# Attention with unnormalised shares as the stationary operand, a span table issued one unit sooner, and eight modulation tiles moved

## The chip, the cores and the metric

The kernel runs on 8 cores of one Trainium2 chip. Every core computes 128 of the 1024 output rows, from its own copy of the inputs, and no core talks to another. A time is the device time of one execution in microseconds (us), that of the slowest core. The engines are TensorE (PE), VectorE (DVE), ScalarE (ACT), GpSimd (POOL) and SyncE (SP); SP and POOL issue the transfers. A weight load of TensorE (PEld) overlaps its matmuls.

## What is computed

Two layers, float32 throughout. The first layer is a gated linear recurrence over the sequence with an MLP, the second is attention over a window of 128 keys with shared keys and values, and an MLP. Each sub-layer has an RMS norm and a shift, a scale and a gate that depend on a conditioning vector. Cut to what matters here:

```python
sh1, sc1, g1, sh2, sc2, g2 = jnp.split(c_act @ ada_w[l] + ada_b[l], 6, axis=-1)   # "modulation"
...
q = (h @ w_q + b_q).reshape(B, nc, CHUNK, SW_KV_HEADS, SW_GROUP, SW_HEAD_DIM)
s = jnp.einsum('bnqhgd,bnkhd->bhgnqk', q, k_band) * (SW_HEAD_DIM ** -0.5)
s = jnp.where(valid[:, None, :], s, -jnp.inf)
p = jax.nn.softmax(jnp.concatenate([s, sink], axis=-1), axis=-1)[..., :-1]
o = jnp.einsum('bhgnqk,bnkhd->bnqhgd', p, v_band).reshape(B, T, D_MODEL)
y = o @ w_o
x = x + g1 * y
```

There are 16 query heads of 64 numbers, 4 key heads, and 192 keys for the 128 queries of a core.

## The kernel before

**Weights.** All weights come in 184 units of 128x1024 (512 KB), in the order of `PARTS`: gates and values of the recurrence in two halves (`f0`, `i0`, `f1`, `i1`), its queries and output gates (`q`, `g`), its output (`out`), the first MLP (`w1`, `w2`), keys and values (`kv`), attention queries (`sq`), attention output (`so`) and the second MLP (`m1`, `m2`). A unit passes through three queues, each in the order of the units: SP loads it into a slot of `raw` (L444), ACT copies it to `w_hi` in the matmul's reduced format (L543, `hi_upto`), DVE subtracts that from it for `w_lo` (L884, `lo_upto`). The product of an activation (also split in two) and a weight is then three matmuls. `w_hi` and `w_lo` have five slots (`SPLIT`), so the copy of unit u waits until TensorE is done with unit u - 5. The last twelve units are loaded ahead into memory that is free by then (`last_units`, L454), once all modulation tiles are used.

**Modulation.** The vectors of the modulation come from 112 tiles of 128x1024. POOL issues their loads (L506), DVE multiplies each with the conditioning vector and sums (L891, 1.2 us a tile). A load waits until the tile before it in the same slot is used. There are 6 slots up to tile `ADA_BEFORE` (three of them are slots of `raw`, lent until the queries), and 3 behind it. The table in lines 53 and 54 says how many tiles DVE does at each place: in the gates, in the value phases (`ADA_VALUES`, eight places, once for each half `g`), in the second MLP product of layer one (`ADA_W2`) and in the attention queries (`ADA_Q1`).

**Spans.** At the start of the recurrence's queries, ScalarE converts a table `spans_raw` of 128x1472 to `spans` (L688); TensorE starts the stage when that is done. SP issues the table's load (L480) at unit `q` + 5, behind the load of unit `q` + 4, which waits for modulation tiles in the slot that was lent. The table itself waits for `kt_done`, since it lies where the recurrence's arguments lay.

**Attention.** The four key heads are taken as four quarters a of four query heads each. A quarter is: scores on TensorE (`att_scores`); maxima and a subtraction on DVE (`maxima`); exponentials on ACT (`exps`, L818); sums and inverse sums on DVE (`sums`); the multiplication of the 4x192 shares of every query by the inverse sum on POOL (L522); turning the shares, so that keys lie on partitions, on TensorE (`att_turn`), copied out by ACT (`turned`, L823, L824); the product with the values (`att_out`), for which the values are the stationary operand and the turned shares move, so that it comes out as heads by queries; and its split in two by ACT and DVE (`heads_hi` L828, `heads_lo` L1242). The output product `wide("so", ...)` takes these. On ACT the order is exponentials 0, then for each a: exponentials a + 1, copy of the turned a, high part a.

Of the kernel before, what the change touches and what calls it, by code (L numbers as in the profile page):

```python
# [17 lines left out]
P = 128  # L18
# [3 lines left out]
KT = D // P  # L22
TILES = T // P
HALO = 64
# [15 lines left out]
KEYS = OWN  # L40
# [13 lines left out]
    ((0, 3, 2), (12, 8, 3)), (1, 3, 3, 3, 4, 4, 4, 3), (0,) * KT, (3, 3, 2, 2, 2, 2, 0, 0), (2, 2))  # L54
# [84 lines left out]
def build(nc, xT, weights, ada, cbc_in, cols, consts_in, spans_in, masks_in, fin_in, out):  # L139
# [3 lines left out]
    with ctx:  # L143
# [102 lines left out]
        xt = in_zone("xt", 26, [P, D])  # L246
        o_hl1 = in_zone("o_hl1", 0, [P, KT, 2, P], f32r)
# [48 lines left out]
        as_ready, as_step, sm_step, as_exp, as_norm = (sem(n) for n in ("as_ready", "as_step", "sm_step", "as_exp", "as_norm"))  # L296
# [135 lines left out]
        def _(eng):  # L432
# [37 lines left out]
            for u in range(4, FIRST_EXTRA):  # L470
# [16 lines left out]
        def _(eng):  # L487
# [43 lines left out]
        def _(eng):  # L531
# [269 lines left out]
            for gq in range(2):  # L801
# [29 lines left out]
            hi_upto(PARTS["so"] + 2)  # L831
            exps(0)
            for a in range(4):
                if a < 3:
                    exps(a + 1)
                turned(a)
                heads_hi(a)
# [38 lines left out]
        def _(eng):  # L876
# [363 lines left out]
            def heads_lo(a):  # L1240
                eng.wait_ge(oh_done, a + 1)
                eng.tensor_tensor(o_hl1[:, 2 * a:2 * a + 2, 1, :], heads4(bank[6 + a % 2][:, 0:2 * P], P),  # L1242
                                  o_hl1[:, 2 * a:2 * a + 2, 0, :].bitcast(f32), ALU.subtract).then_inc(ol_done, 1)

            maxima(0)
            for a in range(4):
                if a < 3:
                    maxima(a + 1)
                sums(a)
                if a < 3:  # L1250
                    lo_upto(PARTS["so"] + a)
            for a in range(3):
                heads_lo(a)
# [51 lines left out]
        def _(eng):  # L1305
# [339 lines left out]
            def att_turn(a):  # L1645
                eng.wait_ge(as_norm, a + 1)
# [8 lines left out]
            def att_out(a):  # L1655
# [5 lines left out]
                for half in range(2):  # L1661
# [170 lines left out]
```

## Time and profile before

| | us |
|---|---|
| median of 3 runs (769.87 to 788.24) | 770.93 |
| the profiled execution | 778.56 |
| its span, on the slowest core (core 2) | 776.7 |
| its other cores | 755.9 to 772.3 |
| busy on core 2: PE, DVE, ACT, POOL | 661.1, 575.8, 405.7, 68.7 |
| moved by DMA | 166.5 MB, mean 214 GB/s |

All times below are of the profiled execution, in us from the start of core 2's span. Of the stages that the change touches, the value phases lie at about 122 to 163 and 226 to 273, the recurrence's queries begin at 284.5, the second MLP product runs from about 499 to 571, the attention queries from 595 to 609, the attention from there to 649, and the output product from 649 to 660.5. A row of a timeline is the start, the duration, engine, line, operation and operands, and in brackets how long the engine stood before it and what released it.

### The profile page before, as it was taken

The numbers are of one execution on the slowest core, as the hardware profiler recorded it, in microseconds if no ns is written. First come the engines' busy times: TensorE is split into PE (matmuls) and PEld (weight loads), VectorE is DVE, ScalarE is ACT, GpSimd is POOL, SyncE is SP. The second block draws the span as 40 slices with busy tenths as digits, with TensorE's granted clock in tenths as the row PEclk, the third lists the DMA queues.
The fourth block names the chain that finished last, engine by engine and source line by source line (L and its number), as shares of the span: only waits on it lengthen the run. The fifth ranks groups of instructions, "written<-read, shape, count | busy, mean of one in ns | idle before, by whom it ended". The sixth has DMA issues, their size and how long they took to land.

```text
span 776.7 us, 9583 instructions; the slowest of 8 cores (755.9 to 776.7 us)
## 1 busy us (share of the span) xinstructions
PE 661.1 (85%) x3520; PEld 565.6 (73%) x3520; DVE 575.8 (74%) x914; ACT 405.7 (52%) x602; POOL 68.7 (9%) x116
## 2 busy tenths in 40 slices
PE   3179688999999959887877999999969658699995
PEld 1068556788777859886777999999958447488784
DVE  1798259767888545696668899988867565799795
ACT  4564662133561248621555666654545645688772
POOL 0000002313213200000000000011100130000000
PEclk9679899999999989997978999999988769799998
DMA  8987065979759865340125577899983593599820
GB/s 256 331 277 242 14 212 172 322 279 328 247 168 306 321 229 168 131 133 32 29 70 160 162 221 234 226 295 331 325 320 109 152 387 89 177 326 359 292 115 27
DMA packets 45486, 166.50 MB, mean 214 GB/s; under 512 B 4944, under 2 KB 5072, under 8 KB 45440
## 3 DMA queue, kind: packets, MB, share of 16 engines
q1 hardware_dynamic: 31280, 114.24, 44.7%
q0 software_dynamic: 14160, 51.65, 20.2%
q8 instruction: 28, 0.46, 0.3%
q14 instruction: 18, 0.15, 0.1%
HBM read 165.35 MB, written 0.52 MB: 214 GB/s over the span
## 4 chain that ended last, share of the span: by engine, by line
PE 49%; issue 19%; DVE 15%; DMA 10%; ACT 4%; POOL 1%; SPq 1%; ACTq 0%; DVEq 0%; POOLq 0%
PE bank L1307 48%; DMA raw<-in_weights 6%; DMA ada_raw<-in_ada 4%; DVE w_lo L884 3%; DVE e_b L1028 2%; DVE ada_raw L891 1%; DMA spans_raw<-in_spans 1%; ACT w_hi L543 1%; POOL p_b L522 1%; DVE bank L992 1%; SPq L458 1%; DVE a_own L1062 1%; DVE xn L1145 0%; DVE lf_ring L988 0%; DVE hl L1141 0%
## 5 line engine op out<-in xcount | busy, mean ns | idle before, releaser
L884 DVE TENSOR_TENSOR w_lo<-raw,w_hi 128x1024 fp32r<-128x1024 f32 x176 | 211.3, 1220 | 49.5 <-ACT w_hi L543 47.2
L1307 PE MATMUL bank<-w_hi,h 128*128 128x512 f32 x640 | 205.9, 403 | 19.9 <-DVE h L428 16.0
L543 ACT ACTIVATE w_hi<-raw 128x1024 fp32r<-128x1024 f32 x176 | 184.3, 1056 | 52.0 <-PE bank L1307 25.9
L1307 PEld LDWEIGHTS bank<-w_hi,h 128*128 128x128 f32 x640 | 121.7, 193 | 49.6 <-issue 20.5
L1307 PE MATMUL bank<-w_lo,h 128*128 128x512 f32 x320 | 127.3, 398 | 0.0
L1307 PE MATMUL bank<-hl,w_hi 128*128 128x384 f32 x288 | 89.4, 380 | 9.2 <-DVE hl L1141 9.2
L891 DVE CUSTOM_DVE_ANT_0 ada_raw<-ada_raw,cact 128x1024 f32<-128x1024 f32 x60 | 72.1, 1222 | 17.5 <-DMA ada_raw<-in_ada 16.8
L1307 PE MATMUL bank<-hl,w_lo 128*128 128x192 f32 x288 | 74.7, 259 | 0.0
L1307 PE MATMUL bank<-hid,w_hi 128*128 128x384 f32 x256 | 72.9, 359 | 0.0
L1307 PEld LDWEIGHTS bank<-w_lo,h 128*128 128x128 f32 x320 | 61.5, 192 | 13.8
L1307 PEld LDWEIGHTS bank<-hl,w_hi 128*128 128x128 f32 x288 | 56.7, 197 | 11.2 <-issue 9.8
L1307 PE MATMUL bank<-hid,w_lo 128*128 128x192 f32 x256 | 64.1, 250 | 0.0
L506 POOL DMA_DIRECT2D ada_raw<-in_ada x57 | 30.8, 540 | 349.4 <-DVE ada_sum L891 349.4
L1307 PEld LDWEIGHTS bank<-hl,w_lo 128*128 128x128 f32 x288 | 58.1, 202 | 0.0
L658 ACT ACTIVATE t_b<-bank 128x192 f32<-128x192 f32 x68 | 22.5, 331 | 62.2 <-PE bank L1307 62.2
L891 DVE CUSTOM_DVE_ANT_0 raw<-raw,cact 128x1024 f32<-128x1024 f32 x39 | 46.6, 1222 | 7.4 <-DMA raw<-in_ada 7.2
L1307 PE MATMUL bank<-h,w_hi 128*128 128x384 f32 x128 | 40.8, 382 | 11.8 <-ACT spans L688 8.9
L1307 PEld LDWEIGHTS bank<-hid,w_lo 128*128 128x128 f32 x256 | 48.9, 191 | 0.0
L1307 PEld LDWEIGHTS bank<-hid,w_hi 128*128 128x128 f32 x256 | 48.1, 188 | 0.0
L647 ACT ACTIVATE v_ring<-bank 128x512 f32<-128x512 f32 x12 | 7.2, 597 | 65.1 <-PE bank L1307 65.1
L1307 PE MATMUL bank<-w_hi,hid 128*128 128x512 f32 x128 | 39.8, 392 | 1.5 <-DVE w_lo L884 1.5
L1307 PEld LDWEIGHTS bank<-h,w_hi 128*128 128x128 f32 x128 | 25.8, 201 | 13.0 <-issue 9.1
(236 smaller groups left out, 1043.5 us busy)
## 6 DMA issues: line engine op xcount, KB each, us to landing
raw<-in_weights SPq DMA_DIRECT2D x176, 512.0 KB, 5.7
ada_raw<-in_ada POOLq DMA_DIRECT2D x57, 512.0 KB, 7.7
raw<-in_ada POOLq DMA_DIRECT2D x39, 512.0 KB, 7.2
x_all<-in_xT SPq DMA_DIRECT2D x8, 512.0 KB, 10.4
ada_h<-in_ada SPq DMA_DIRECT2D x8, 512.0 KB, 18.1
raw_h<-in_weights SPq DMA_DIRECT2D x1, 2560.0 KB, 9.6
ada_raw<-in_ada SPq DMA_DIRECT2D x3, 512.0 KB, 17.8
ada_raw<-in_weights SPq DMA_DIRECT2D x1, 1536.0 KB, 13.0
```

The costliest lines, as they stand in the source:

```text
L458: eng.dma_start(x_all[:, k, :], xT[k]).then_inc(x_in[k], 16)
L506: eng.dma_start(ada_place(t), ada[t]).then_inc(ada_in[ada_slot(t)], 16)
L522: eng.tensor_tensor(p_b[:, m, :], p_b[:, m, :], stat[:, 7, m].rearrange("p (s o) -> p s o", o=1) .broadcast_to([P, 4, KEYS]), ALU.mult).th ...
L543: eng.activation(w_hi[:, v % SPLIT, :], raw_place(v), ACT.Copy).then_inc(hi_done, 1)
L647: eng.activation(value_tile(n, gc), value_bank(g, n), ACT.Copy).then_inc(v_done, 1)
L658: eng.activation(t_b[:, i % 2, :], product_bank(i)[:, OWN:2 * OWN], ACT.Copy).then_inc(pa_t, 1)
L884: eng.tensor_tensor(w_lo[:, v % SPLIT, :], raw_place(v), w_hi[:, v % SPLIT, :].bitcast(f32), ALU.subtract).then_inc(lo_done, 1)
L891: eng.tensor_tensor_reduce(out=ada_place(a), in0=ada_place(a), in1=cact[:, 0, :], scale=1.0, scalar=0.0, op0=ALU.mult, op1=ALU.add, accum_ ...
L992: eng.tensor_tensor(gate_bank(g, n), gate_bank(g, n), f, ALU.subtract).then_inc(lnk_done, 1)
L1028: ins = eng.tensor_tensor(spans4[:, :, :, side, :], spans4[:, :, :, side, :], src[:, :, :, side, :], ALU.mult)
L1062: eng.copy_predicated(a_own[:, m, :], mask_own(j).rearrange("p (o n) -> p o n", o=1) .broadcast_to([P, 4, P]), heads4(bank[so % 4], P)).th ...
L1307: return eng.matmul(o, a, b, start=start, stop=stop, skip_group_check=loose)
```

## The change

The shares are no longer normalised before they are turned: the turn waits for the exponentials. In the product with the values, the turned shares are the stationary operand and the values move, so that it comes out as queries by heads (128x64 for each head). There a DVE operation (`normalised`) multiplies the rows of queries by the inverse sums, TensorE turns the result back (`rows_turn`, two turns for a quarter), and the splits read that. POOL has no part in it. The order of the pieces on ACT, DVE and PE is written anew, and four of the output product's weight units are copied and split before the maxima begin. The load of the span table is issued one unit sooner. The table of the modulation tiles gets four more in each value phase, four fewer in the second MLP product, and none in the attention queries; `ADA_BEFORE` goes from 94 to 102.

```diff
 ADA_GATES, ADA_VALUES, ADA_QUERIES, ADA_W2, ADA_Q1 = (
-    ((0, 3, 2), (12, 8, 3)), (1, 3, 3, 3, 4, 4, 4, 3), (0,) * KT, (3, 3, 2, 2, 2, 2, 0, 0), (2, 2))
+    ((0, 3, 2), (12, 8, 3)), (2, 4, 4, 4, 4, 4, 4, 3), (0,) * KT, (3, 3, 2, 2, 0, 0, 0, 0), (0, 0))
...
-                if u == PARTS["q"] + SPLIT:
+                if u == PARTS["q"] + RAW_EARLY:
                     wait(eng, kt_done, GROUPS * (TILES - 1))
                     eng.dma_start(spans_raw[:, :], spans_in).then_inc(tables_in, 16)
...
-            eng.wait_ge(a_zero, 2)
-            for a in range(4):
-                m = slice(4 * a, 4 * a + 4)
-                eng.wait_ge(sm_step, 3 * a + 3)
-                eng.tensor_tensor(p_b[:, m, :], p_b[:, m, :], stat[:, 7, m].rearrange("p (s o) -> p s o", o=1)
-                                  .broadcast_to([P, 4, KEYS]), ALU.mult).then_inc(as_norm, 1)
...
                     hi_upto(PARTS["sq"] + KT - 1)
                     gate_row(0)
+                    hi_upto(PARTS["so"] + 3)
+            for gq in range(2):
                 eng.wait_ge(qt_ready, gq + 1)
...
             def heads_hi(a):
-                eng.wait_ge(pv_ready, a + 1)
-                eng.activation(o_hl1[:, 2 * a:2 * a + 2, 0, :], heads4(bank[6 + a % 2][:, 0:2 * P], P), ACT.Copy)\
+                eng.wait_ge(ot_ready, a + 1)
+                eng.activation(o_hl1[:, 2 * a:2 * a + 2, 0, :], heads4(bank[6 + a % 2][:, 2 * P:4 * P], P), ACT.Copy)\
                    .then_inc(oh_done, 1)
...
+            def normalised(a):
+
+                eng.wait_ge(pv_ready, a + 1)
+                eng.wait_ge(sm_step, 3 * a + 3)
+                of_tile = lambda ap: ap.rearrange("p (j h n) -> p j h n", j=2, h=2)
+                eng.tensor_tensor(of_tile(o_rows[:, a, :]), of_tile(bank[6 + a % 2][:, 0:2 * P]),
+                                  stat[:, 7, 4 * a:4 * a + 4].rearrange("p (h j o) -> p j h o", h=2, o=1)
+                                  .broadcast_to([P, 2, 2, HALO]), ALU.mult).then_inc(on1_done, 1)
...
+            lo_upto(PARTS["so"] + 3)
             maxima(0)
-            for a in range(4):
-                if a < 3:
-                    maxima(a + 1)
-                sums(a)
-                if a < 3:
-                    lo_upto(PARTS["so"] + a)
-            for a in range(3):
-                heads_lo(a)
+            maxima(1)
+            sums(0)
+            maxima(2)
+            sums(1)
+            maxima(3)
+            normalised(0)
+            sums(2)
+            normalised(1)
+            heads_lo(0)
+            sums(3)
+            normalised(2)
+            heads_lo(1)
+            normalised(3)
+            heads_lo(2)
...
             def att_turn(a):
-                eng.wait_ge(as_norm, a + 1)
+                eng.wait_ge(as_exp, a + 1)
...
-                        mm(o, va[:, 0, hd:hd + HALO], pT0[:, s, :], True, False)
-                        ins = mm(o, va[:, 1, hd:hd + HALO], pT1[:, s, :], False, True)
+                        mm(o, pT0[:, s, :], va[:, 0, hd:hd + HALO], True, False)
+                        ins = mm(o, pT1[:, s, :], va[:, 1, hd:hd + HALO], False, True)
...
+            def rows_turn(a):
+                eng.wait_ge(on1_done, a + 1)
+                for jj in range(2):
+                    ins = turn(bank[6 + a % 2][:, (2 + jj) * P:(3 + jj) * P], o_rows[:, a, jj * P:(jj + 1) * P])
+                ins.then_inc(ot_ready, 1)
 
             for a in range(3):
                 att_scores(a)
-            for a in range(4):
+            att_turn(0)
+            att_scores(3)
+            att_out(0)
+            att_turn(1)
+            att_out(1)
+            rows_turn(0)
+            for a in (2, 3):
                 att_turn(a)
-                if a == 0:
-                    att_scores(3)
                 att_out(a)
+                rows_turn(a - 1)
```

The last `rows_turn(3)` stands behind the first unit of the output product.

Three places, as the instructions are queued. First SP's queue around the span table, before; `raw` is a weight unit's slot, and the brackets name the semaphores waited for:

```order
L476 DMA stage_66<-in_masks 128x1472 [waits h_ready]
L444 DMA raw<-in_weights 128x1024 [waits lo_done] x12
L444 DMA raw<-in_weights 128x1024 [waits ada_done]
L480 DMA spans_raw_71<-in_spans 128x1472 [waits kt_done]
L444 DMA raw<-in_weights 128x1024 [waits ada_done] x2
```

The same place of the changed kernel:

```order
L478 DMA stage_66<-in_masks 128x1472 [waits h_ready]
L446 DMA raw<-in_weights 128x1024 [waits lo_done] x12
L482 DMA spans_raw_71<-in_spans 128x1472 [waits kt_done]
L446 DMA raw<-in_weights 128x1024 [waits ada_done] x3
L446 DMA raw<-in_weights 128x1024 [waits lo_done] x100
```

The table's load now stands ahead of all three weight loads that wait for modulation tiles. Second, ACT's queue in the attention, before, from the second quarter's exponentials on; `p_b` are the shares, `pT0` and `pT1` the turned shares, `o_hl1` the parts for the output product:

```order
L818 ACTIVATE p_b_97<-p_b_97,stat 128x192 [waits as_step]
L818 ACTIVATE p_b_97<-p_b_97,stat 128x192 x3
L819 ACTIVATE stat<-stat 128x4
L823 ACTIVATE pT0_98<-bank4_5 128x512 [waits pt_ready]
L824 ACTIVATE pT1_99<-bank4_5 64x512
L828 ACTIVATE o_hl1_107<-bank6_7 128x2x128 [waits pv_ready]
L818 ACTIVATE p_b_97<-p_b_97,stat 128x192 [waits as_step]
L818 ACTIVATE p_b_97<-p_b_97,stat 128x192 x3
L819 ACTIVATE stat<-stat 128x4
L823 ACTIVATE pT0_98<-bank4_5 128x512 [waits pt_ready]
```

And of the changed kernel, from the third quarter's exponentials on:

```order
L815 ACTIVATE p_b_97<-p_b_97,stat 128x192 [waits as_step]
L815 ACTIVATE p_b_97<-p_b_97,stat 128x192 x3
L816 ACTIVATE stat<-stat 128x4
L820 ACTIVATE pT0_98<-bank4_5 128x512 [waits pt_ready]
L821 ACTIVATE pT1_99<-bank4_5 64x512
L815 ACTIVATE p_b_97<-p_b_97,stat 128x192 [waits as_step]
L815 ACTIVATE p_b_97<-p_b_97,stat 128x192 x3
L816 ACTIVATE stat<-stat 128x4
L825 ACTIVATE o_hl1_108<-bank6_7 128x2x128 [waits ot_ready]
L820 ACTIVATE pT0_98<-bank4_5 128x512 [waits pt_ready]
```

The third and fourth quarters' exponentials no longer stand behind the copy of a product (`o_hl1`), but behind the copies of turned shares alone. Third, PE's queue where the last quarter ends and the output product begins, before; the moving operand is named first, the stationary one second:

```order
L1307 MATMUL bank6_7<-pT0_98,va_94 64x128
L1307 MATMUL bank6_7<-pT1_99,va_94 64x128
L1307 MATMUL bank0_1<-w_hi,o_hl1_107 128x512 [waits ol_done,lo_done,as_step]
L1307 MATMUL bank0_1<-w_hi,o_hl1_107 128x512
L1307 MATMUL bank0_1<-w_lo,o_hl1_107 128x512
```

And of the changed kernel:

```order
L1326 MATMUL bank6_7<-va_94,pT0_98 128x64
L1326 MATMUL bank6_7<-va_94,pT1_99 128x64
L1599 MATMUL bank6_7<-consts,o_rows_107 128x128 [waits on1_done]
L1599 MATMUL bank6_7<-consts,o_rows_107 128x128
L1326 MATMUL bank0_1<-w_hi,o_hl1_108 128x512 [waits ol_done,lo_done,as_step]
L1326 MATMUL bank0_1<-w_hi,o_hl1_108 128x512
L1326 MATMUL bank0_1<-w_lo,o_hl1_108 128x512
L1326 MATMUL bank0_1<-w_hi,o_hl1_108 128x512 x2
L1326 MATMUL bank0_1<-w_lo,o_hl1_108 128x512
L1599 MATMUL bank6_7<-consts,o_rows_107 128x128 [waits on1_done]
```

The operands of the values' product are exchanged; the turns of the third quarter's rows stand behind it, and those of the fourth within the output product.

## Rows read from the trace of the kernel before

**Rows 1.** The cores: span of each, and mean granted TensorE clock

```profile
core 1: 770.1 us, clock 0.933
core 2: 776.7 us, clock 0.920
core 3: 755.9 us, clock 0.938
```

**Rows 2.** Busy time by stretch: length, busy us (and instructions) by engine, granted clock, DMA

```profile
core 2: us, PE busy (x) PEld busy (x) DVE busy (x) ACT busy (x) POOL busy (x), PEclk, DMA share, GB/s
...
230.00:270.00 40.00, 40.00 (x197) 32.31 (x197) 28.73 (x51) 6.06 (x9) 12.37 (x23) 1.00 0.98 327
540.00:560.00 20.00, 20.00 (x143) 20.00 (x142) 17.45 (x25) 9.82 (x13) 3.17 (x6) 1.00 0.99 333
...
609.00:650.00 41.00, 23.22 (x139) 18.81 (x138) 21.20 (x49) 18.89 (x46) 10.76 (x7) 0.67 0.66 236
```

**Rows 3.** Timeline of DVE at the ends of the two value phases

```profile
164.29 1.23 DVE L884 TENSOR_TENSOR w_lo<-raw,w_hi 128x1024 fp32r<-128x1024 f32 x1 [6.51 <-ACT w_hi L543]
...
263.42 1.23 DVE L891 CUSTOM_DVE_ANT_0 ada_raw<-ada_raw,cact 128x1024 f32<-128x1024 f32 x1 [0.67 <-DMA ada_raw<-in_ada]
...
270.08 1.23 DVE L884 TENSOR_TENSOR w_lo<-raw,w_hi 128x1024 fp32r<-128x1024 f32 x1 [5.43 <-ACT w_hi L543]
```

**Rows 4.** Timelines of ACT, SP's queue and PE at the span table

```profile
247.52 0.69 ACT L620 ACTIVATE kt_b<-bank,vecs 128x512 f32<-128x512 f32 x1 [1.03 <-PE bank L1307]
...
275.59 0.43 SPq L480 DMA_DIRECT2D spans_raw<-in_spans  x1
...
282.82 1.43 ACT L688 ACTIVATE spans<-spans_raw 128x1472 fp32r<-128x1472 f32 x1 [5.52 <-DMA spans_raw<-in_spans]
...
284.51 0.66 PE L1307 MATMUL bank<-h,w_hi 128*128 128x384 f32 x1 [8.88 <-ACT spans L688]
...
288.28 1.52 PE L1307 MATMUL bank<-spans,lf_split 128*128 128x512 f32 x6
```

**Rows 5.** Timelines of PE, ACT and DVE at the end of the second MLP product

```profile
570.78 2.46 PE L1307 MATMUL bank<-sq,consts 128*128 128x192 f32 x14
...
572.39 1.06 ACT L543 ACTIVATE w_hi<-raw 128x1024 fp32r<-128x1024 f32 x1 [1.26 <-DMA raw<-in_weights]
573.36 0.31 ACT L658 ACTIVATE t_b<-bank 128x192 f32<-128x192 f32 x1
...
574.63 0.35 DVE L1016 TENSOR_TENSOR y_b<-bank,t_b 128x192 f32<-128x192 f32 x1
```

**Rows 6.** Timelines of PE and DVE at the first scores

```profile
613.01 2.93 PE L1307 MATMUL bank<-kTa,qT 64*128 64x192 f32 x16 [1.28 <-ACT qT L811]
...
616.93 1.23 DVE L891 CUSTOM_DVE_ANT_0 ada_raw<-ada_raw,cact 128x1024 f32<-128x1024 f32 x1 [6.74 <-DMA ada_raw<-in_ada]
```

**Rows 7.** Timelines of all engines in the attention (x16 is one quarter's product)

```profile
620.67 1.01 DVE L1217 SCALAR_TENSOR_TENSOR p_b<-bank,consts 128x384 f32<-128x384 f32 x2
...
620.79 1.49 ACT L818 ACTIVATE p_b<-p_b,stat 128x192 f32<-128x192 f32 x4 [3.74 <-DVE stat L1228]
...
626.90 1.97 PE L1580 MATMUL bank<-consts,p_b 128*128 128x128 f32 x8 [5.80 <-POOL p_b L522]
628.80 1.65 PE L1307 MATMUL bank<-kTa,qT 64*128 64x192 f32 x8
...
628.90 0.60 ACT L823 ACTIVATE pT<-bank 128x512 f32<-128x512 f32 x1 [4.15 <-PE bank L1580]
...
632.79 1.09 PE L1580 MATMUL bank<-consts,p_b 128*128 128x128 f32 x8
635.76 2.88 PE L1307 MATMUL bank<-pT,va 128*64 128x128 f32 x16 [1.88 <-ACT pT L824]
...
636.23 2.36 POOL L522 TENSOR_TENSOR p_b<-p_b,stat 128x768 f32<-128x768 f32 x1 [4.62 <-DVE stat L1238]
...
647.72 1.58 PE L1307 MATMUL bank<-pT,va 128*64 128x128 f32 x16 [1.16 <-ACT pT L824]
649.23 0.74 PE L1307 MATMUL bank<-w_hi,o_hl 128*128 128x512 f32 x2
```

**Rows 8.** Timeline of PE: pieces with 128 stationary and 128 moving columns

```profile
266.45 1.05 PE L1307 MATMUL bank<-v_ring,kt_b 128*128 128x128 f32 x8
```

More of the change, by code:

```diff
@@ L295, in build @@
         q_ready, q_out, qt_ready, qt_done = (sem(n) for n in ("q_ready", "q_out", "qt_ready", "qt_done"))
[L296 removed]
+        as_ready, as_step, sm_step, as_exp, ot_ready, on1_done = (
+            sem(n) for n in ("as_ready", "as_step", "sm_step", "as_exp", "ot_ready", "on1_done"))
         pt_ready, pt_done, pv_ready, oh_done, ol_done = (
@@ L826, in heads_hi @@
             def heads_hi(a):
-                eng.wait_ge(pv_ready, a + 1)
-                eng.activation(o_hl1[:, 2 * a:2 * a + 2, 0, :], heads4(bank[6 + a % 2][:, 0:2 * P], P), ACT.Copy)\
+                eng.wait_ge(ot_ready, a + 1)
+                eng.activation(o_hl1[:, 2 * a:2 * a + 2, 0, :], heads4(bank[6 + a % 2][:, 2 * P:4 * P], P), ACT.Copy)\
                    .then_inc(oh_done, 1)
-            hi_upto(PARTS["so"] + 2)
+            hi_upto(PARTS["so"] + 4)
             exps(0)
-            for a in range(4):
-                if a < 3:
-                    exps(a + 1)
-                turned(a)
-                heads_hi(a)
+            exps(1)
+            turned(0)
+            exps(2)
+            turned(1)
+            exps(3)
+            heads_hi(0)
+            turned(2)
+            heads_hi(1)
+            turned(3)
+            heads_hi(2)
+            heads_hi(3)
             u0 = PARTS["so"]
@@ L1660, in att_out, with wide @@
                 wait(eng, ol_done, a - 1)
-                for half in range(2):
-                    for jj in range(2):
-                        j = 2 * a + jj
-                        hd = (2 * (j // 4) + half) * HALO
-                        o = bank[6 + a % 2][HALO * half:HALO * half + HALO, jj * P:(jj + 1) * P]
+                for jj in range(2):
+                    for half in range(2):
+                        hd = (2 * ((2 * a + jj) // 4) + half) * HALO
+                        at = jj * P + half * HALO
+                        o = bank[6 + a % 2][:, at:at + HALO]
                         s = 4 * a + 2 * half + jj
-                        mm(o, va[:, 0, hd:hd + HALO], pT0[:, s, :], True, False)
-                        ins = mm(o, va[:, 1, hd:hd + HALO], pT1[:, s, :], False, True)
+                        mm(o, pT0[:, s, :], va[:, 0, hd:hd + HALO], True, False)
+                        ins = mm(o, pT1[:, s, :], va[:, 1, hd:hd + HALO], False, True)
                 ins.then_inc(pv_ready, 1)
+            def rows_turn(a):
+                eng.wait_ge(on1_done, a + 1)
+                for jj in range(2):
+                    ins = turn(bank[6 + a % 2][:, (2 + jj) * P:(3 + jj) * P], o_rows[:, a, jj * P:(jj + 1) * P])
+                ins.then_inc(ot_ready, 1)
             for a in range(3):
                 att_scores(a)
-            for a in range(4):
+            att_turn(0)
[5 more added lines that the diff above has]
+            for a in (2, 3):
                 att_turn(a)
-                if a == 0:
-                    att_scores(3)
                 att_out(a)
-            def wide(part, n, lhs, ready, between=None):
+                rows_turn(a - 1)
+            def wide(part, n, lhs, ready, between=None, at=BATCH):
                 for b in range(n):
                     u = PARTS[part] + b
-                    if between and b == BATCH:
+                    if between and b == at:
                         between()
```

7 lines of the change are left out of this document (4 added, 3 removed).

## The prediction, made before the changed kernel was run

> **What bounds the kernel now.** I read the spans of the cores first, then the busy time by stretch, then the timelines at the four places that the change touches. The profiled execution takes 778.56 us, of which 776.7 are the span of core 2 and 1.9 lie around it; core 3 needs 755.9 [rows 1]. All cores do the same work, so what core 2 loses against core 3 is waiting. In the long products TensorE is busy without a gap, at full clock, while the DMA share is 0.98 and 0.99: value phase and second MLP product leave neither room [rows 2]. In the attention stretch, 609 to 650, TensorE is busy 23 of 41 us at a granted clock of 0.67 [rows 2]: a chain of short steps, handed from engine to engine, sets the time there. A stall ahead of a product delays everything behind it, so time taken off such a chain reaches the end unless something else is late.
>
> **Spans one unit sooner.** The span table is issued at 275.59 and keeps ScalarE waiting 5.52 us, from 277.30 to 282.82; TensorE stands 8.88 us and starts the queries at 284.51 [rows 4]. It is late because SyncE issues it behind a weight load that waits for modulation tiles. In the new order only the key arguments hold it back; the last of these ends at about 248.2 [rows 4]. A transfer of 0.75 MB that then lands before 277.3 takes the whole wait away: ScalarE converts at 277.3 (1.43 us), TensorE starts at about 278.9. **5.6 us** saved; nothing else waits there, unless VectorE is late (next part).
>
> **Eight modulation tiles moved.** Four go to each value phase, four leave the second MLP product, four leave the queries. A tile is 0.52 MB, 1.6 us at the 327 GB/s of the value phase, and 1.2 us of VectorE. The value phases can hide it: VectorE stands 6.51 us before its weight split at 164.29 and 5.43 us before that at 270.08 [rows 3]. Four tiles cost 4 x 1.6 = 6.4 us there. In the first phase that fills the gap. In the second the last tile before the gap comes at 263.42; with 6.4 us and 2.3 us for the span table at that rate, it comes at 272.1 and ends at 273.3. The three splits (3.5 us) and three more tiles (3.5 us) behind that, the same 1.2 us each, end at 280.3. TensorE wants VectorE's low parts of the gates after the first query tile, which took 284.51 to 288.28 [rows 4], so from 278.9 at 282.7: 2.4 us left. I cost this at **nothing**. Without that cover it costs what VectorE is late, and the queries are late next; POOL's clearing of the score tiles moves behind the last of these tiles and has some 50 us to spare.
>
> What it gives back. At the end of the second MLP product the squares, which TensorE runs behind its last product, begin at 570.78, so ScalarE could have taken the result at 571.0. It took it at 573.36, behind weight copies that waited for their transfers (572.39), and VectorE's sum started at 574.63, behind a split [rows 5]. With seven fewer tile transfers in the second half of that product (four moved, three fetched ahead) the weights come in time: 2.4 + 0.8 = **3.2 us**. In the queries VectorE waits 6.74 us for a tile whose slot was freed only after the one before, and ends it at 618.2; the scores of the first quarter are ready at 614.5, half of the 2.93 us after 613.01 [rows 6]. That is 3.7 us, counted in the next sum.
>
> **Attention.** A quarter is four heads. Gone is POOL's multiplication (2.36 us, with TensorE's turn behind it [rows 7]) from the chain of every quarter; the turn now waits for the exponentials alone. New is a multiplication of 128x256 by VectorE behind the product, two turns, and ScalarE's copy behind those. That is no shorter path for one quarter; but exponentials now stand ahead of the waits on ScalarE, and TensorE starts the next quarter's turn right behind an output. Durations, slow and fast clock: turn 1.97 and 1.09; product 2.88 and 1.58; scores 1.65 slow; exponentials 1.7; copy of the turned 1.1; VectorE's maxima 2.4 [rows 7, 8]. ScalarE has four weight copies of 1.06 us [rows 5] ahead of the second query copy, 4.2 us, but can begin them while TensorE is still at the queries' product, where it stood idle before. So I set the scores' start back by 0.1 only.
>
> The product with the operands exchanged is in no row. Bounds: the old 16 pieces at 1.58 (fewer columns move, nothing hidden is lost), and 16 pieces with 128 stationary columns and 128 moving ones, 8 of which took 1.05 us [rows 8]: 2.10. I take 2.0, nearer the row with the same stationary size. The Trainium skill (TensorE: Matmul & The Clock Gate, LDWEIGHTS) speaks against the exchange: a load costs by the stationary's columns, here 128 for 64. By its formula 16 loads take 1.7 instead of 0.85 us.
>
> The chain, in us of core 2: scores 614.6; maxima 617.0; exponentials 618.7; turn, slow, 620.7; scores of the last quarter 622.4; product, slow, 625.2. I expect the fast clock from there, since TensorE has no gap from 618.9 on; before, in the same state, it came after some 5 us of such work. Then, for the second quarter, turn 626.3, copy 627.4, product 629.4, turn of the rows 629.7. Third and fourth add 1.1 + 1.1 + 2.0 + 0.3 = 4.5 each: 638.7. Ten handoffs of 0.06: 639.3 for the start of the output product, which was 649.23 [rows 7]. Less 0.3 for the last rows' turn inside that product: **9.6 us**, with the 3.7. VectorE and ScalarE have room in this: per quarter VectorE has its maxima of 2.4 us and short pieces (an estimate of 2), ScalarE 1.7 + 1.1 and one copy of half a us, of 4.5 us, and most of their work is done by then. The output product then has four of its units ready; it has no wait for weights ahead of it.
>
> **Sum.** 5.6 + 3.2 + 9.6 = 18.4: core 2 from 776.7 to 758.3, the execution from 778.56 to 760.2. This execution is 7.6 us above the median of the runs, 770.93, which is nearer to core 1 (770.1 [rows 1]); there the tile wait is absent and its attention span shrinks by 6, with 5.8 for the spans and 2.6 for the product: 14.4, so 756.5. I take **757.5 us**, between them. Of the move's own bounds: a core with no transfer wait, like core 3, gains only about 6; I forecast 753 to 762 for the likeliest case.
>
> **Rivals.**
> - *The slow clock stays through attention.* For: the stretch has 0.67 now, and ScalarE's copies leave gaps of 1.1 us in each quarter. Against: 1.58 us products appear between gaps of 1.2 us [rows 7]. All slow, each of the three last quarters costs 1.97 + 1.1 + 2.9 + 0.5 = 6.5 instead of 4.5: 6 us more, 763.5. The Trainium skill (TensorE: Matmul & The Clock Gate, PE-mode transpose) says that transposes do not count as activity for the clock, and turns are half the work here; it is this rival that the rule supports.
> - *The moved tiles spill.* For: 327 GB/s is all that this phase has shown, and a core with less of a gap than 5.4 us exists if waits differ between cores. One us of bandwidth loss in four tiles each way makes VectorE late by 4 to 6: 762.
> - *More is freed.* For: 13 of the 20.8 us between cores 2 and 3 are lost behind the queries' start; if all the transfer waits after 500 us vanish in all cores, and the product costs 1.58: 4 to 6 us more, 752.
> - *The other side: no cover at all.* If the slowest core's value phases hide none of the moved transfers, the price is 8 x 1.6 + 2.3 for the table = 15.1 us against 14.4 gained: 771.6, slower than before. It decides once VectorE's gaps of 6.5 and 5.4 us [rows 3] are gone, that is, with transfers at under half the rate seen. Little speaks for it.
>
> **How the numbers follow.** Forecast 0.55; slow clock 0.15; spill 0.12; more freed 0.14; no cover 0.04. The range of 8 in 10 takes the forecast's 753 to 762, the slow clock's and the spill's 763.5 and 762 with 2.5 us of room above, and the better part of the fourth case: 751 to 766. A measurement of this kernel can tell about 2% from no change: faster means below 755.5. All of "more freed" and a third of the forecast lie there: 0.34. Slower by over 2%, above 786, needs more than any case: 0.02. The rest, 0.64, is within 2%.
>
> **What would show each step.** ScalarE's conversion of the spans follows its key copies without a wait, TensorE's 8.9 us gap is about 3.3. VectorE's wait before the splits near 164 and 270 is below 1 us, TensorE has no new gap at the first gates or queries. No weight copy waits for a transfer in the last tile of the second MLP product. Maxima begin right at the scores; from them to the output product it takes about 24.7 us instead of 30.9, with products of 1.6 to 2.1 us. I am wrong if that stretch stays above 29, if the splits' lateness shows up as a wait of TensorE, or if the query stage is entered no sooner.

## The result, and the profile after

| | before | changed |
|---|---|---|
| median of the executions (us) | 770.93 (the three shown ahead of the prediction) | 761.67 (761.34 to 762.96) |
| profiled execution; its span, on core 2 | 778.56; 776.7 | 762.96; 760.9 |
| ratio of undisturbed executions, 95% interval | | 0.9884 (0.9867 to 0.9900) |

In some executions of most kernels here the cores of one die or of both show a lower granted clock and take longer; the ratios, and the medians given with the experiments, are of the other executions, called undisturbed.

The change takes 1.2% off, about 9 us. The direction was forecast and the time lies inside the range, but the median was put at 757.5, that is 13.4 us less than before: a third of the forecast gain did not come. The change stays within the 2% that the prediction took as its bound for no change.

The cores of the changed kernel's profiled execution, to be read against [rows 1]:

```profile
core 0: 753.8 us, clock 0.940
core 1: 760.0 us, clock 0.929
core 2: 760.9 us, clock 0.925
core 3: 757.3 us, clock 0.931
...
core 6: 750.8 us, clock 0.942
```

Cores 1 to 3 are the slowest and have the lowest mean clock. Core 3, the fastest before, takes 1.4 us longer now. To see why, I cut each core's span at the same five events of its timeline (us; the first five columns are lengths of stretches):

| core | TensorE's gap ahead of the recurrence's queries | squares behind the second MLP product to next product | first scores to first maxima | maxima to output product | output product to end | span |
|---|---|---|---|---|---|---|
| before, 2 | 8.88 | 10.31 | 5.28 | 30.94 | 127.5 | 776.7 |
| before, 3 | 6.75 | 7.40 | 1.54 | 27.60 | 127.0 | 755.9 |
| changed, 2 | 3.24 | 7.41 | 0.96 | 30.09 | 129.0 | 760.9 |
| changed, 3 | 3.24 | 7.41 | 0.96 | 31.85 | 127.5 | 757.3 |
| changed, 0 | 3.24 | 7.40 | 0.96 | 24.94 | 128.3 | 753.8 |

Three columns do on all eight cores what the prediction said. The fourth does it on five cores (24.94 to 24.96), and on cores 1 (31.85), 2 and 3 it does not. ACT and PE of core 2 at the span table, answering to [rows 4]:

```profile
275.83 0.41 ACT L660 ACTIVATE kT<-bank 128x256 f32<-128x256 f32 x1
276.10 1.45 ACT L683 ACTIVATE spans<-spans_raw 128x1472 fp32r<-128x1472 f32 x1
```

```profile
272.65 1.91 PE L1471 MATMUL bank<-consts,k 128*128 128x128 f32 x16
277.81 0.66 PE L1326 MATMUL bank<-h,w_hi 128*128 128x384 f32 x1 [3.24 <-ACT spans L683]
```

The conversion has no bracket: the table was there. DVE's splits behind the value phases on core 2, answering to [rows 3]:

```profile
163.23 1.23 DVE L887 TENSOR_TENSOR w_lo<-raw,w_hi 128x1024 fp32r<-128x1024 f32 x1 [1.12 <-ACT w_hi L538]
...
272.25 3.49 DVE L887 TENSOR_TENSOR w_lo<-raw,w_hi 128x1024 fp32r<-128x1024 f32 x3
...
279.10 0.76 DVE L1079 TENSOR_TENSOR lf_split<-lf,lf_split 128x256 fp32r<-128x256 f32 x2
```

The waits of 6.51 and 5.43 us are 1.12 and none: the gaps took the eight tiles. The low parts of the gates are done at 279.86, and the first query tile keeps TensorE busy until 281.6, where the product that needs them begins without a wait. So they were in time. Now the attention, PE's timeline of core 3, where [rows 7] show core 2 before. The change of shape is in the operands: `va,pT 128*128 128x64` has the turned shares stationary and 64 columns of values moving.

```profile
599.13 0.92 PE L1326 MATMUL bank<-kTa,qT 64*128 64x192 f32 x8 [0.56 <-DVE p_b L1220]
602.11 1.97 PE L1599 MATMUL bank<-consts,p_b 128*128 128x128 f32 x8 [2.06 <-ACT stat L816]
604.00 1.65 PE L1326 MATMUL bank<-kTa,qT 64*128 64x192 f32 x8
605.59 3.67 PE L1326 MATMUL bank<-va,pT 128*128 128x64 f32 x16
609.05 1.91 PE L1599 MATMUL bank<-consts,p_b 128*128 128x128 f32 x8
612.13 3.67 PE L1326 MATMUL bank<-va,pT 128*128 128x64 f32 x16 [1.16 <-ACT pT L821]
...
626.06 3.67 PE L1326 MATMUL bank<-va,pT 128*128 128x64 f32 x16 [1.16 <-ACT pT L821]
629.52 0.63 PE L1599 MATMUL bank<-consts,o_rows 128*128 128x128 f32 x2
629.81 1.20 PE L1326 MATMUL bank<-w_hi,o_hl 128*128 128x512 f32 x2
```

and the same for core 0, from its third quarter on:

```profile
616.37 2.05 PE L1326 MATMUL bank<-va,pT 128*128 128x64 f32 x16 [1.16 <-ACT pT L821]
618.22 0.64 PE L1599 MATMUL bank<-consts,o_rows 128*128 128x128 f32 x2
618.64 1.91 PE L1599 MATMUL bank<-consts,p_b 128*128 128x128 f32 x8
621.72 3.67 PE L1326 MATMUL bank<-va,pT 128*128 128x64 f32 x16 [1.16 <-ACT pT L821]
```

A product of a quarter takes 2.0 us at 2.4 GHz and 3.67 at 1.2. On core 3 all four are slow. On core 0, and on the four other cores with 24.9 us, the first three are fast, and the fourth is slow. The granted clock of core 3 by stretches of 5 us (columns as in [rows 2]) says the same:

```profile
600.00:605.00 5.00, 2.94 (x16) 2.40 (x16) 4.79 (x14) 3.73 (x12) 0.00 (x0) 0.65 0.97 292
605.00:610.00 5.00, 5.00 (x27) 4.49 (x24) 4.73 (x14) 1.99 (x6) 0.00 (x0) 0.50 0.99 326
610.00:615.00 5.00, 3.84 (x19) 3.35 (x17) 1.62 (x6) 2.55 (x7) 0.00 (x0) 0.50 0.97 344
615.00:620.00 5.00, 3.84 (x19) 3.28 (x18) 2.05 (x5) 1.46 (x3) 0.00 (x0) 0.50 0.96 339
620.00:625.00 5.00, 4.90 (x23) 4.33 (x23) 0.85 (x2) 0.45 (x2) 0.00 (x0) 0.50 0.11 45
625.00:630.00 5.00, 3.94 (x19) 3.94 (x20) 0.23 (x1) 1.01 (x2) 0.00 (x0) 0.50 0.00 0
```

TensorE is busy all of 605 to 610 by the profile, and the clock stays at 0.50. So the rival "the slow clock stays through attention" came, on three cores of eight, and the slowest core sets the time.

### The profile page after: what moved, and what is told of

Same layout as the page of the kernel before. It is cut to its first block, busy times and chain, and to the rows that moved or that the text cites. A ratio compares the mean times of both kernels' runs of the same rounds, so it can differ in the third digit from the quotient of the medians.

```text
span 760.9 us, 9602 instructions; the slowest of 8 cores (750.8 to 760.9 us)
## 1 busy us (share of the span) xinstructions
PE 665.0 (87%) x3528; PEld 567.5 (75%) x3528; DVE 577.4 (76%) x918; ACT 404.3 (53%) x602; POOL 60.2 (8%) x112
## 4 chain that ended last, share of the span: by engine, by line
PE 47%; issue 32%; DVE 11%; DMA 4%; ACT 4%; SPq 1%; POOL 1%; DVEq 0%; POOLq 0%; ACTq 0%
PE bank L1326 47%; DMA raw<-in_weights 3%; DVE w_lo L887 2%; DVE e_b L1031 2%; DMA ada_raw<-in_ada 1%; DVE ada_raw L894 1%; DVE bank L995 1%; DVE a_own L1065 1%; SPq L460 1%; DVE lf_ring L991 0%; ACT w_hi L538 0%; ACT L603 0%; DVE x_all L948 0%; DVE ada_h L894 0%; DVE a_halo L1071 0%
## 5 line engine op out<-in xcount | busy, mean ns | idle before, releaser
L894 DVE CUSTOM_DVE_ANT_0 ada_raw<-ada_raw,cact 128x1024 f32<-128x1024 f32 x57 | 68.8, 1222 | 17.0 <-DMA ada_raw<-in_ada 16.9
L1326 PEld LDWEIGHTS bank<-w_lo,h 128*128 128x128 f32 x320 | 61.2, 191 | 13.7
L894 DVE CUSTOM_DVE_ANT_0 raw<-raw,cact 128x1024 f32<-128x1024 f32 x42 | 50.8, 1223 | 7.9 <-DMA raw<-in_ada 7.6
L653 ACT ACTIVATE t_b<-bank 128x192 f32<-128x192 f32 x68 | 22.4, 329 | 62.0 <-PE bank L1326 61.9
L508 POOL DMA_DIRECT2D ada_raw<-in_ada x54 | 29.2, 540 | 287.6 <-DVE ada_sum L894 287.6
L1326 PE MATMUL bank<-h,w_lo 128*128 128x192 f32 x128 | 33.4, 261 | 0.0
## 6 DMA issues: line engine op xcount, KB each, us to landing
ada_raw<-in_ada SPq DMA_DIRECT2D x3, 512.0 KB, 18.4
```

The source lines that it names most:

```text
L508: eng.dma_start(ada_place(t), ada[t]).then_inc(ada_in[ada_slot(t)], 16)
L653: eng.activation(t_b[:, i % 2, :], product_bank(i)[:, OWN:2 * OWN], ACT.Copy).then_inc(pa_t, 1)
L894: eng.tensor_tensor_reduce(out=ada_place(a), in0=ada_place(a), in1=cact[:, 0, :], scale=1.0, scalar=0.0, op0=ALU.mult, op1=ALU.add, accum_ ...
L1326: return eng.matmul(o, a, b, start=start, stop=stop, skip_group_check=loose)
```

## The experiments

All ratios are against executions of the kernel before on the same chip, whose median was 771.6, 772.3 and 771.7 us in the three groups. Stretches by core are those of one profiled execution of each run.

### The parts one by one

**Spans alone** (the one line `u == PARTS["q"] + RAW_EARLY`).

> The kernel before with one edit, the span table issued one unit sooner. Forecast's step: TensorE's gap ahead of the recurrence's queries falls from 6.5 to 10.3 us to 3.3 on every core, all of it reaches the end: about 766, 5 us less than 770.9. Rival, it is given back: the tiles and weights behind it come no sooner, the stretch from the queries' start to the end of the second MLP product grows by the same 3 to 6 us on the slowest core, 770 to 771.

766.42 us, 0.9930 (0.9908 to 0.9953): 5.2 us off, the first alternative. The gap is 3.24 us on all cores. The slowest core (7) still has 10.15 us from the squares to the next product and 30.98 us in the attention.

**Tiles alone** (the table).

> The kernel before with the changed table of modulation tiles alone. Forecast's step: the value phases hide the eight tiles, no weight copy waits for its transfer at the end of the second MLP product (the stretch from the squares' start to the next product is 7.4 us on all cores instead of up to 10.3), and the maxima start 1 us behind the scores instead of up to 5.3: 767 to 768.5. Rival, the tiles spill: the queries' product starts later by 2 us or more and the time stays at 770 to 772.

764.28 us, 0.9903 (0.9875 to 0.9932): 7.3 us off, more than the 3 to 5 expected. All cores have 7.4 us behind the squares and 0.95 to 1.00 us from scores to maxima, as said. What I had not seen is that the tiles also bring the span table forward. The table stood behind a weight load that waits for modulation tiles, and these are now used earlier. The issue on SP and the conversion on ACT of core 5:

```profile
268.42 0.78 SPq L480 DMA_DIRECT2D spans_raw<-in_spans  x1
```

```profile
278.16 1.43 ACT L688 ACTIVATE spans<-spans_raw 128x1472 fp32r<-128x1472 f32 x1 [2.53 <-DMA spans_raw<-in_spans]
```

On the same core before it was issued at 276.52, and ScalarE waited 5.08 us for it. TensorE's gaps are 3.24 to 5.89 us here instead of 6.5 to 10.3. The two edits share part of their gain.

**Both, the attention as before.**

```diff
+    ((0, 3, 2), (12, 8, 3)), (2, 4, 4, 4, 4, 4, 4, 3), (0,) * KT, (3, 3, 2, 2, 0, 0, 0, 0), (0, 0))
...
+                if u == PARTS["q"] + RAW_EARLY:
```

> The kernel before with the changed table of tiles and the span table issued one unit sooner: the changed kernel without its attention. TensorE's gap ahead of the queries is 3.3 us, the maxima start 1 us behind the scores, and from there to the output product it takes 27.9 to 31.0 us. Theory, the attention gains nothing here, since its slowest cores keep the low clock: 759 to 762, as the changed kernel. Rival, the attention still gives 3 us or more of the changed kernel's 761.7: 765 or more.

760.82 us, 0.9861 (0.9829 to 0.9892), 11.4 us off. That is the whole gain of the change and, if anything, more; the intervals overlap. Its slowest core, 3 (762.1), took 30.98 us through the attention, the other seven 27.8 to 28.0. Within these intervals the new attention gives nothing to the time of this program.

**Attention alone** (the changed kernel with the old table of tiles and the old place of the span table).

> The changed kernel with the old table of tiles and the old place of the span table's load: the attention alone is changed. Forecast: from the maxima to the output product 24.7 us on every core, where it was 27.5 to 31.0, so about 764.5. Rival, the low clock stays on some cores: there it takes 31 to 32 us (products of 3.67 us), no less than before, and since the slowest core sets the time, 770 to 772, no gain. The profiled run of the changed kernel has cores of both kinds.

Its two undisturbed executions took 777.0 and 777.7 us, 1.0076 (1.0050 to 1.0102): slower than before, and worse than both expectations. The low clock explains part (29.8 to 31.9 us on six cores). The rest is on DVE, of core 3, where the scores started at 610.25:

```profile
611.44 1.22 DVE L894 CUSTOM_DVE_ANT_0 ada_raw<-ada_raw,cact 128x1024 f32<-128x1024 f32 x1 [3.80 <-DMA ada_raw<-in_ada]
...
612.79 4.62 DVE L887 TENSOR_TENSOR w_lo<-raw,w_hi 128x1024 fp32r<-128x1024 f32 x4
617.34 1.01 DVE L1220 SCALAR_TENSOR_TENSOR p_b<-bank,consts 128x384 f32<-128x384 f32 x2
```

The four early splits stand between the last modulation tile and the maxima. When the tile is late they are late too, and the maxima start 6.0 to 7.1 us behind the scores on every core. Without tiles in the queries the same splits end before the scores begin (on core 3 of the changed kernel at 596.22, the scores at 597.00), and the maxima start 0.96 us behind the scores. So emptying the queries of tiles is what makes the early splits free.

**The changed kernel again**, beside the runs below.

> The changed kernel itself again, beside the others: 761 to 763, with cores at about 25 us and others at 30 to 32 us from the maxima to the output product. If the slow cores of its profiled run were chance: all cores at 25 us and 757 to 758, as forecast.

762.50 us, 0.9887 (0.9863 to 0.9910). From the maxima to the output product 24.9 to 25.1 us on four cores, 30.1 on cores 3, 5, 6 and 7. Which cores fall changes; that some do, does not.

### Does idle time lower the clock?

Spare products were put into TensorE's gaps, into banks that are free there:

```diff
+            def filler(out, n):
+                eng.wait_ge(va_done, 1)
+                for i in range(n):
+                    mm(out[:, 0:2 * P], ones, va[:, 0, :], True, True)
...
                 ins.then_inc(qt_ready, 1)
+                filler(bank[4], 9)
...
                 att_scores(a)
+            filler(bank[4], 12)
             att_turn(0)
...
             att_turn(1)
+            filler(bank[7], 4)
...
                 att_turn(a)
+                wait(eng, ol_done, a - 1)
+                filler(bank[6 + a % 2], 4)
```

> The changed kernel with spare matrix products (128 stationary, 256 moving columns, results not used) in TensorE's gaps of the attention: 9 behind each of the two turns of the queries, 12 ahead of the first turn of the shares, 4 behind each later turn of shares. Theory 1, the granted clock falls because TensorE stands idle there: the full clock holds on all cores, products take 2.0 us, 25 to 25.5 us from the maxima to the output product on every core, the output product starts at the full clock, slowest core 754 to 757. Theory 2, the clock falls for another reason (turns, or what the other cores draw): some cores still have products of 3.67 us, and the spare products delay them by 1 to 3 us more: 762 to 765.

762.47 us, 0.9885 (0.9860 to 0.9910), no faster than the changed kernel, but every core has the full clock and 25.6 us from the maxima to the output product. The time went ahead of it. Each spare product is two matmuls, 0.45 us in all, so nine take 4.05 us in a gap of 1.4:

```profile
593.71 4.05 PE L1326 MATMUL bank<-va,consts 128*128 128x256 f32 x18
```

The scores came 22.3 us behind the start of the queries' product instead of 17.6: the spare products were too many. With as many as fit (3, 4 and 2 in place of 9, 12 and 4):

> The changed kernel with spare matrix products in the same places as in the run with 9, 12 and 4 of them, but only as many as fit into TensorE's gaps at the full clock: 3 behind each turn of the queries, 4 ahead of the first turn of the shares, 2 behind each later turn. If the idle gaps are what lowers the clock: the full clock on all cores, scores 17.7 us behind the queries' product (not 22.3), 25 us from the maxima to the output product, 755 to 757. If the longer filling was needed or the clock falls for another reason: cores with 30 us and more remain, 761 to 763.

755.64 us, 0.9788 (0.9756 to 0.9820). All eight cores take 22.02 or 22.03 us from the maxima to the output product, with all 32 products at 2.0 us; the clock of core 2 from 601 to 632:

```profile
601.00:632.00 31.00, 28.38 (x190) 23.28 (x189) 23.16 (x50) 18.75 (x41) 0.00 (x0) 1.00 0.88 299
```

In the changed kernel the same stretch of core 2 had 0.56. So the low clock comes neither from the turns alone nor from what the other cores draw: the turns are the same here and the other cores draw no less, and it does not come once TensorE's gaps are filled. Only ahead of the first turn:

> The changed kernel with spare matrix products only ahead of the first turn of the shares (3 behind each turn of the queries, 4 before the first turn of shares), none within the quarters. If the clock falls because of the gaps before the first turn alone: 25 us on all cores, 755 to 757. If the 1.2 us gaps of every quarter lower it too: the clock falls later, in the third or fourth quarter, and the stretch is 25 to 30 us with a slow start of the output product, 757 to 761.

760.44 us, 0.9851 (0.9823 to 0.9879). Two quarters are fast on every core, and then the clock falls, at once on cores 2, 4, 6 and 7 (27.1 to 27.3 us), a quarter later on the others (24.8 to 25.2). Core 2:

```profile
614.29 2.00 PE L1326 MATMUL bank<-va,pT 128*128 128x64 f32 x16 [1.16 <-ACT pT L821]
616.12 0.39 PE L1599 MATMUL bank<-consts,o_rows 128*128 128x128 f32 x2
616.35 1.82 PE L1599 MATMUL bank<-consts,p_b 128*128 128x128 f32 x8
619.33 3.68 PE L1326 MATMUL bank<-va,pT 128*128 128x64 f32 x16 [1.16 <-ACT pT L821]
```

Only within the quarters:

> The changed kernel with spare products within the quarters only (2 behind each of the last three turns of shares), none ahead of the first turn. If the fall begins ahead of the first turn and activity within the quarters brings the full clock back: the first product at 3.67 or between, the later ones at 2.0 us, about 24 to 26 us from the maxima to the output product, 756 to 759. If the fall, once begun, lasts: 31 us or more on some cores, 761 to 764.

756.42 us, 0.9809 (0.9787 to 0.9832). The first product is slow on four cores (3.67), every later one takes 2.0: 24.7 us on these four, 22.0 to 22.1 on the others. Core 1:

```profile
610.31 3.67 PE L1326 MATMUL bank<-va,pT 128*128 128x64 f32 x16
...
616.86 2.00 PE L1326 MATMUL bank<-va,pT 128*128 128x64 f32 x16
```

So the quarters of the changed kernel are what keeps the clock down, or lets it fall again; the gap ahead of the first turn costs one quarter at most.

### Is it the exchanged operands?

**The old order of the operands**, all later steps as in the changed kernel:

```diff
-                        mm(o, pT0[:, s, :], va[:, 0, hd:hd + HALO], True, False)
-                        ins = mm(o, pT1[:, s, :], va[:, 1, hd:hd + HALO], False, True)
+                        mm(o, va[:, 0, hd:hd + HALO], pT0[:, s, :], True, False)
+                        ins = mm(o, va[:, 1, hd:hd + HALO], pT1[:, s, :], False, True)
```

> The changed kernel with the old order of the operands in the product with the values (values stationary, turned shares moving), so the result lies as heads by queries while the later steps still take it as queries by heads: the output is not the reference's, the steps and their number are. Measures the exchange by itself. If the exchange costs what its rows say, 2.00 for 1.58 us at the full clock and 3.67 for 2.88 at the low one: per core 1.7 to 3.2 us less from the maxima to the output product, 23.3 us on fast cores, 28.7 on slow ones, 758.5 to 760. Rival, the shorter product leaves TensorE idle for longer and more cores fall to the low clock: 761 or more.

753.55 us, 0.9777 (0.9738 to 0.9817), better than I expected from the durations: 8 us less than the changed kernel, and 7 us less than the run on the same chip with both edits and the attention as before. Its output is not the reference's, since the later steps take the result in the other layout. With 64 stationary columns and 128 moving, seven cores take 20.9 to 21.0 us, one 22.4, all products but one 1.58. Nothing was put into the gaps, which still hold 1.16 us each. Core 3:

```profile
608.58 1.58 PE L1326 MATMUL bank<-pT,va 128*64 128x128 f32 x16
...
620.32 1.58 PE L1326 MATMUL bank<-pT,va 128*64 128x128 f32 x16 [1.16 <-ACT pT L821]
```

**128 moving columns, the shares still stationary.** Here the later steps fit the layout. Each piece moves the values of both halves and half of the result is not used:

```diff
-                        hd = (2 * ((2 * a + jj) // 4) + half) * HALO
-                        at = jj * P + half * HALO
-                        o = bank[6 + a % 2][:, at:at + HALO]
...
-                        mm(o, pT0[:, s, :], va[:, 0, hd:hd + HALO], True, False)
...
+                        hd = (2 * a + jj) // 4 * P
+                        at = (2 * jj + half) * P
+                        o = bank[6 + a % 2][:, at:at + P]
...
+                        mm(o, pT0[:, s, :], va[:, 0, hd:hd + P], True, False)
```

> The changed kernel, but every piece of the product moves 128 columns of values instead of 64, half of the result not used; the turned shares stay stationary, and the multiplication by the inverse sums is made in two pieces. Theory, the few moving columns are what lets the clock fall: products of 2.0 to 2.1 us on all cores after the first quarter, 23 to 24 us from the maxima to the output product, 755 to 757. Rival, it is the turned shares as the stationary operand or the turns: cores with products of 3.67 us or more and 30 us and over remain, 761 to 763.

756.19 us, 0.9800 (0.9785 to 0.9815). A product takes 2.05 us, 0.05 more than with half the columns, and 22.3 to 23.7 us lead to the output product on all cores. Core 3 over the same stretches as above, again with the gaps as they are:

```profile
600.00:605.00 5.00, 3.60 (x24) 2.57 (x21) 4.40 (x10) 3.19 (x7) 0.00 (x0) 0.54 0.98 282
605.00:610.00 5.00, 5.00 (x25) 4.11 (x24) 4.73 (x14) 3.60 (x10) 0.00 (x0) 0.50 0.92 310
610.00:615.00 5.00, 3.84 (x31) 3.57 (x31) 4.04 (x12) 3.10 (x10) 0.00 (x0) 0.93 0.98 336
615.00:620.00 5.00, 3.84 (x35) 3.57 (x34) 2.35 (x8) 1.48 (x4) 0.00 (x0) 1.00 0.97 353
620.00:625.00 5.00, 3.84 (x30) 3.42 (x29) 1.46 (x6) 1.83 (x4) 0.00 (x0) 1.00 0.89 329
```

Here too the clock falls ahead of the first turn, but on every core it is back by the end of the first product and stays. From 610 to 620 TensorE's busy time is 3.84 of 5 us in both kernels, at 0.50 in the one and at 0.93 and 1.00 in the other. **With spare products ahead of the first turn** (3 and 4, as above) besides:

> The run with 128 moving columns and, besides, spare products ahead of the first turn of shares only (3 behind each turn of the queries, 4 before the first turn of shares). With only 64 moving columns these fillers did not keep the clock after the second quarter. If the columns decide: the full clock throughout on all cores, about 22 us from the maxima to the output product as with all gaps filled, 754 to 757. If not: a fall in the third or fourth quarter, 24 us and more, 758 to 761.

755.64 us, 0.9793 (0.9772 to 0.9814). All cores take 22.2 us, the full clock throughout. Core 2, where the same spare products with 64 moving columns had 2.00 and then 3.68 us:

```profile
612.03 2.05 PE L1330 MATMUL bank<-va,pT 128*128 128x128 f32 x16 [1.16 <-ACT pT L821]
...
616.33 2.05 PE L1330 MATMUL bank<-va,pT 128*128 128x128 f32 x16 [1.16 <-ACT pT L821]
```

This is the closest pair: the fillers, the gaps of 1.16 us and the stationary shares are the same, and only the columns moved in the product differ (with one DVE multiplication made in two pieces). In the time it cannot be told from the run without the spare products. Both beat the changed kernel and the kernel before.

## Why the prediction was partly wrong

**Spans, right.** 5.64 us of TensorE's gap on core 2 for a forecast of 5.6, and 5.2 us of the time when done alone. That the moved tiles would bring the table forward by themselves was missing; with both edits in, it adds nothing.

**Moved tiles, right.** They cost nothing in the value phases. VectorE was ready at 279.9 for a forecast of 280.3. Behind the squares core 2 gained 2.9 us (forecast 3.2), ahead of the maxima 4.3 (3.7). Together with the spans they give 11.4 us in the median, more than the 8.4 I had for an execution like core 1's. Part of the difference may be that only one core had about 31 us in the attention in each of the two runs with the moved tiles and the old attention, and three cores had it before; no run separates this.

**The product, right at the full clock only.** I took 2.0 us from the bounds 1.58 and 2.10; it is 2.00. At the low clock I kept the old product's 2.88, in the chain and in the rival; it is 3.67. The stationary side sets the duration: with the same loads, 64 moving columns take 2.00 and 128 take 2.05. The Trainium skill (TensorE: Matmul & The Clock Gate, LDWEIGHTS) says that a load costs by the stationary's columns. These runs agree in that, though its formula gave 1.7 us, an estimate, for the loads, and the product took 2.00.

**The chain of steps, its total met by luck.** 24.7 us were forecast, and five cores took 24.94 to 24.96. But the forecast had the first product slow and everything behind it fast. These cores had the first three products fast and the last turn and product slow. The first product took 0.9 us less than forecast, the middle quarters 4.3 to 4.5 us for 4.5, and the last quarter 6.8 for 4.5. In the run with spare products within the quarters four cores came close to the forecast's course, and they too took 24.7 us, with a first product and a second turn that cost 1.6 us more than in the sum. The four that had the full clock from the first product on took 22.0 to 22.1.

**The clock, wrong. This is the step that failed:** "I expect the fast clock from there, since TensorE has no gap from 618.9 on; before, in the same state, it came after some 5 us of such work." What came back after such work before was the clock of a chain with other pieces: 64 columns stationary and 128 moving. I had costed the exchange for its duration alone and carried the clock over as if it were not touched by it. The experiments on the operands show that it is. With 128 moving columns, in either order, and gaps of 1.16 us, the clock is back by the end of the first quarter and stays. With 64 it stays down for three or four quarters on some cores and falls by the fourth on the others.

The second half of the step, that a clock once back would stay, did not hold before either. [Rows 7] have a turn at the full clock (1.09 us at 632.79) and then a product of 2.88 at 635.76. Core 2 before, in the third quarter:

```profile
638.64 1.32 PE L1580 MATMUL bank<-consts,p_b 128*128 128x128 f32 x8
642.39 2.70 PE L1307 MATMUL bank<-pT,va 128*64 128x128 f32 x16 [2.44 <-DVE o_hl L1242]
```

This is the old shape, with a gap of 1.88 us ahead of the second product and up to 2.44 ahead of the third; cores 1, 2 and 5 of the kernel before did this. So 128 moving columns do not keep the clock in every chain. What the experiments show is that they kept it in the new chain, where 64 did not. Whether its shorter gaps are why no core fell there with the old shape, no run shows.

**What it cost.** Core 2 gained 0.85 us from maxima to output product where 6.2 were forecast, and core 3 lost 4.25. The low clock also reaches into the output product on all cores but core 2: its first pieces take 1.20 us instead of 0.74 [rows 7], and from its start to the turns behind it these seven cores need 19.1 to 19.4 us, where 18.2 were needed before. Core 2 has 129.0 us to the end instead of 127.5 for another reason: TensorE waits for low parts of weights in the last product for 2.5 us in all, and waited 1.5.

**The rival.** "The slow clock stays" was priced at 763.5 and given 0.15. Its mechanism came, on part of the cores, at 761.7 to 762.5. Its price used the old product's 2.9 us at the low clock: a slow quarter costs 7.0 us on core 3, not 6.5. The argument against it, products of 1.58 us between gaps of 1.2, stood on the old product's shape. The Trainium skill (TensorE: Matmul & The Clock Gate, PE-mode transpose) says that transposes do not count as activity for the clock in the way that other work does. The runs neither show nor refute that: the turns are the same in the run with 128 moving columns, and there the clock comes back. So the turns alone do not decide here.

**How it adds up.** The time is that of the slowest core. Three cores had about 30 us or more in one traced execution of the changed kernel and four in the other, and the other six executions lie at 761.3 to 765.3 us, so it is the usual case that at least one core of eight falls early. The forecast of the stretch was met on five cores, that of the time in no execution. On core 2 the four terms gave 5.64 + 2.90 + 4.32 + 0.85 = 13.7 us for 18.4 forecast; 1.5 were lost at the end, and the span still fell by 15.8. The other 3.6 us lie at places that the change does not touch. 1.6 of them are in the stretch from the recurrence's output product to the first MLP, which takes 32.7 to 34.3 us on the cores of either kernel.

**Left open.** What makes one core fall in the first quarter and another in the fourth, with the same program, and which property of the smaller product matters. That the cores differ from one execution to the next (cores 1, 2, 3, then 3, 5, 6, 7) speaks against a fixed place, but no run was made on it.

## What to carry to other kernels

Exchanging the operands of a small product changes more than its duration: read the granted clock of the old pieces only as the clock of that shape, and where a chain of short steps is at stake, measure a form that moves more columns, even if part of its result is thrown away (0.05 us a product here, and 6 us gained). Look at every core's rows for the clock falling again, not only for its coming back. Price a step by the slowest core, not by the typical one: a step that went well on five cores of eight gave nothing here. And before work is put ahead of a chain, look at what stands in front of it in the queue: the early splits were free only because the tiles ahead of them had been moved away.

## What the runs showed of the hardware that I had not expected

- A TensorE that is busy without a gap by the profile can stay at 1.2 GHz: busy 5.00 of 5.00 us from 605 to 610 on core 3, at 0.50, and at 0.50 for the 20 us behind it.
- The clock can fall again in a regular chain that had it: 2.05, then 3.67 us for the same product (core 0). It did so in the kernel before too: a turn of 1.09 us, then a product of 2.88 (core 2).
- Spare products, two of 0.45 us in each gap of 1.2 us and a few ahead of the first turn, hold the full clock on all cores: 22.0 us for the stretch against 24.9 to 31.9.
